# Rings of two, sixteen kept weight pieces, transposes on TensorE, row factors through DRAM, in an eight-core block kernel

**Profile.** One profiled execution on the slowest core, in us unless ns is written; L12 is line 12 of the kernel. 1 busy time (PEld: TensorE's weight loads), 2 busy tenths in 40 slices (PEclk: granted clock), 3 DMA queues, 4 the chain that ended last, 5 costly groups with the idle time before them and its releaser, 6 DMA issues.

```text
span 1418.4 us, 29710 instructions; the slowest of 8 cores (1397.6 to 1418.4 us)
## 1 busy us (share of the span) xinstructions
PE 1349.9 (95%) x7138; PEld 647.4 (46%) x7138; DVE 1064.7 (75%) x1928; ACT 909.3 (64%) x1649; POOL 384.6 (27%) x782
## 2 busy tenths in 40 slices
PE   6889999899999999999999999999999999999995
PEld 2344444444444444544445444444444444444442
DVE  5568888768786787877778877778887787777744
ACT  4677777656776656767666677656666666567712
POOL 4154434433343232322223221022112111011101
PEclk9999999999999999999999999999999999999998
DMA  9997999999999989998999858794687744766561
GB/s 191 184 145 115 160 170 184 155 173 167 208 179 173 200 166 217 205 202 201 221 236 195 227 171 247 200 206 104 211 223 174 215 148 146 195 178 171 157 198 60
DMA packets 149974, 258.00 MB, mean 182 GB/s; under 512 B 39984, under 2 KB 40112, under 8 KB 149808
## 3 DMA queue, kind: packets, MB, share of 16 engines
q0 software_dynamic: 49392, 89.94, 43.3%
q1 hardware_dynamic: 74304, 159.86, 36.4%
q10 hardware_dynamic: 26112, 6.30, 2.5%
HBM read 301.91 MB, written 37.75 MB: 239 GB/s over the span
## 4 chain that ended last, share of the span: by engine, by line
PE 74%; DMA 9%; issue 5%; DVE 5%; ACT 3%; POOL 1%; ACTq 1%; DVEq 0%; POOLq 0%; SPq 0%
PE PS L415 56%; PE PS L410 6%; PE PS L413 5%; DMA WF<-wpk 5%; DMA WR<-wpk 2%; PE PS L433 2%; PE PS L482 1%; DMA KTT<-KT 1%; PE PS L479 1%; PE PS L456 1%; PE PS L470 1%; POOL WF L1769 1%; DMA wbf<-WF 1%; PE PS L444 1%; ACT L684 1%
## 5 line engine op out<-in xcount | busy, mean ns | idle before, releaser
L415 PE MATMUL PS<-HT,WF 128*128 128x512 bf16 x3584 | 828.5, 380 | 8.7 <-DVE XR L1152 3.9
L415 PEld LDWEIGHTS PS<-HT,WF 128*128 128x128 bf16 x3584 | 343.4, 98 | 392.7 <-issue 18.9
L1769 POOL DMA_DIRECT2D WF<-wpk x305 | 168.9, 560 | 246.0 <-PE PS L415 159.8
L1811 POOL TENSOR_SCALAR SMALL<-SMALL 128x4 f32<-128x4 f32 (+1 forms) x101 | 23.5, 233 | 528.7 <-DVE SMALL L1269 404.8
L1168 DVE SCALAR_TENSOR_TENSOR XC<-XA,PAR,XC 128x512 f32<-128x512 f32 x192 | 134.6, 747 | 1.3 <-DVE MSK L1360 0.2
L415 PE MATMUL PS<-SGB,WF 128*128 128x512 bf16 x512 | 114.8, 383 | 2.3 <-DVE SGB L1297 2.3
L415 PE MATMUL PS<-SG,WF 128*128 128x512 bf16 x512 | 112.9, 379 | 0.1
L1269 DVE TENSOR_REDUCE SMALL<-JNK 128x4 f32<-128x512 f32 x64 | 43.8, 685 | 84.5 <-ACT JNK L758 84.5
L1813 POOL TENSOR_TENSOR SMALL<-SMALL,NHALF 128x4 f32<-128x4 f32 (+1 forms) x101 | 95.4, 944 | 15.0
L1204 DVE TENSOR_TENSOR_SCAN BB<-KEEP,BB 128x512 f32<-128x512 bf16 x64 | 78.3, 1223 | 18.9 <-ACT BB L684 18.9
L728 ACT ACTIVATE KTT<-PS 128x512 bf16<-128x512 bf16 x40 | 23.7, 592 | 90.6 <-PE PS L444 90.6
(11 more groups left out here) (136 smaller groups left out, 2248.2 us busy)
## 6 DMA issues: line engine op xcount, KB each, us to landing
WF<-wbf SPq DMA_DIRECT2D x335, 256.0 KB, 4.4
WF<-wpk POOLq DMA_DIRECT2D x305, 256.0 KB, 9.5
XR<-x SPq DMA_DIRECT2D x58, 512.0 KB, 7.8
wbf<-WF SPq DMA_DIRECT2D x80, 256.0 KB, 7.7
y<-XR SPq DMA_DIRECT2D x30, 512.0 KB, 6.0
HT<-xt POOLq DMA_DIRECT2D x28, 256.0 KB, 9.8
WR<-wpk POOLq DMA_DIRECT2D x8, 256.0 KB, 23.6
GA<-xt SPq DMA_DIRECT2D x2, 512.0 KB, 6.6
```

What stands on the lines that cost most here:

```text
L415: ins = pe.matmul(ps[:, :], W[0][:, k * 128:(k + 1) * 128], src, start=k == 0, stop=k == 7)
L1769: pool.dma_start(out=W[:, :], in_=dram["wpk"][p["k"]]).then_inc(sem, 16)
```

**Timings so far.**

| what | value |
| --- | --- |
| time, median of 3 runs | 1425.04 us (1421.34 to 1498.72) |
| the profiled execution: time | 1420.05 us |
| the profiled execution: span of its slowest core | 1418.4 us (cores: 1397.6 to 1418.4) |
| busy on that core: PE, DVE, ACT, POOL | 1349.9, 1064.7, 909.3, 384.6 us |
| granted TensorE clock, mean of each core | 0.988 to 0.995 of full speed |
| DMA moved | 258.00 MB |
| weight loads | WF from wbf 335, WF from wpk 305, WR from wpk 8; stores to wbf 80 |
| DMA transposes | KTT from KT 24, ONT from ONB 24 |

**Reference program.**

```python
h = rms_norm(x, norm_g[l])                       # row factors of h: 1/rms of each row of x
z = h @ w_in[l]                                  # (B,S,8192)
xa, ga, q, f_pre, i_in, gb, gm = jnp.split(z, SPLITS, axis=-1)
xa = causal_depthwise_conv(xa, conv_w[l], conv_b[l])
ya = rg_lru(xa, ...) * jax.nn.silu(ga)           # block-diagonal gates, then h_t = a_t h_{t-1} + u_t
out_a = ya @ proj_a[l]
f = lb + (1.0 - lb) * jax.nn.sigmoid(f_pre); k = 1.0 - f; qh = jax.nn.silu(q)
o = hgrn2_chunked(heads(qh), heads(k), heads(i_in), heads(jnp.log(f)))   # chunks of 64, carried state
yb = rms_norm(o, hg_norm_g[l]) * jax.nn.silu(gb)
out_b = yb @ proj_b[l]
g_a, g_b = jnp.split(jax.nn.sigmoid(gm + b_merge[l]), 2, axis=-1)
x = x + (g_a * out_a + g_b * out_b) @ w_out[l]
return rms_norm(x, final_norm_g)
```

**Change tried.** The rings XC (4), AA, MM and BB (3) become rings of two, GI (2) a single tile; waits follow. The WR pieces become 16 (one semaphore for each group of them), so 72 pieces stream. All keys and head outputs are turned by TensorE, and ONT and the DMA transposes go. DG, its float32 matmuls and ScalarE's copy into RB go; the 128x4 row factors are written to DRAM and read back as a 2 KB row for every partition of RB. The slots of the small operations are listed anew, one list for steps 4 to 30 in most places, where there were two (4 to 20, 21 to 30).

```diff
-DT = 5
...
-KEPT = {PIDX["i", g]: g for g in range(4)}
-KEPT.update({PIDX["wo", g]: 4 + g for g in range(4)})
+KEPT_PARTS = [[PIDX["i", g] for g in range(4)], [PIDX["wo", g] for g in range(4)], [PIDX["wo", g] for g in range(4, 8)],
+              [PIDX["q", 0]], [PIDX["f", 0]], [PIDX["q", 1]], [PIDX["f", 1]]]
+KEPT = {k: slot for slot, k in enumerate(k for part in KEPT_PARTS for k in part)}
+PART_OF = {k: n for n, part in enumerate(KEPT_PARTS) for k in part}
...
-        WR = ring("WR", 8, [128, 1024], BF16)
+        WR = ring("WR", len(KEPT), [128, 1024], BF16)
...
-        ONT = ring("ONT", 2, [128, 4, 128], BF16)
-        DG = ring("DG", 4, [128, 128], F32)
-        XC = ring("XC", 4, [128, TT], F32)
+        XC = ring("XC", 2, [128, TT], F32)
-        GI = ring("GI", 2, [128, TT], F32)
-        AA = ring("AA", 3, [128, TT], F32)
-        MM = ring("MM", 3, [128, TT], F32)
+        GI = sb("GI", [128, TT], F32)
+        AA = ring("AA", 2, [128, TT], F32)
+        MM = ring("MM", 2, [128, TT], F32)
-        BB = ring("BB", 3, [128, TT], F32)
+        BB = ring("BB", 2, [128, TT], F32)
...
             def gate_in(n):
                 act.wait_ge(s.bd, 2 * n + 1)
-                after(act, s.xg, n - 1)
+                after(act, s.xg, n)
...
             def gate_rec(n):
                 act.wait_ge(s.bd, 2 * n + 2)
-                after(act, s.h, n - 2)
+                after(act, s.h, n - 1)
...
             def turn_k(n):
-                if n // 8 < DT:
-                    pe.wait_ge(s.k, n + 1)
...
+                pe.wait_ge(s.k, n + 1)
+                if n == 0:
+                    pe.wait_ge(s.cst, 2)
+                else:
+                    pe.wait_ge(s.st[(n - 1) % 2], ST_END[n - 1])
+                for i in range(4):
+                    ins = pe.transpose(PS[6][:, :].bitcast(BF16)[:, CS[i]], KT[n % 3][:, CS[i]], IDB[:, :])
+                ins.then_inc(s.kt, 1)
...
             def keys(n):
-                else:
-                    act.wait_ge(s.k, n + 1)
-                    act.dma_start(out=L[:, :, :], in_=KT[n % 3][:, :], transpose=True).then_inc(s.dkt[n % 2], 16)
+                act.wait_ge(s.kt, n + 1)
+                act.activation(L[:, :, :].rearrange("p h d -> p (h d)"), PS[6][:, :].bitcast(BF16)[:, 0:512], AF.Copy).then_inc(s.ktt, 1)
...
-            def scale_rows(t, j):
-                pe.wait_ge(s.dg, 4 * (t - 1) + j + 1)
-                if j == 0:
-                    pe.wait_ge(s.aa, 8 * (t - 1) + 4)
-                pe.matmul(PS[4][:, CS[j]], ONF[:, :], DG[j][:, :], start=True, stop=True).then_inc(s.rbm, 1)
...
+            def rstd_out(t):
+                sp.wait_ge(s.rx, t)
+                sp.dma_start(out=dram["rstd"][t].rearrange("j p -> p j"), in_=SMALL[:, 0:4],
+                             allow_slow_non_contiguous=True).then_inc(s.rso, 16)
+
+            def rstd_in(t):
+                sp.wait_ge(s.rso, 16 * t)
+                sp.wait_ge(s.ht, 8 * t)
+                if t == 1:
+                    sp.wait_ge(s.evd, EVD["xa", 0, RAW - 1])
+                rows = dram["rstd"][t].rearrange("j p -> (j p)").unsqueeze(0).to_broadcast([128, TT])
+                sp.dma_start(out=RB[:, :], in_=rows).then_inc(s.rsi, 16)
...
+                    if ph == 2 and 0 <= t < NTILES - 1 and k == 0:
+                        rstd_out(t + 1)
+                    if ph == 2 and 0 <= t < NTILES - 1 and k == 2:
+                        rstd_in(t + 1)
```

More of the change, by code:

```diff
@@ L201, in one @@
             return es.enter_context(nc.semaphore(name))
-        self.dense, self.bd, self.kt, self.qk, self.kv, self.o, self.ot, self.ones, self.rbm = [
-            one("pe_" + n) for n in ("dense", "bd", "kt", "qk", "kv", "o", "ot", "ones", "rbm")]
+        self.dense, self.bd, self.kt, self.qk, self.kv, self.o, self.ot, self.ones = [
+            one("pe_" + n) for n in ("dense", "bd", "kt", "qk", "kv", "o", "ot", "ones")]
         self.eva, self.gi, self.aa, self.lnb, self.ax, self.sm, self.lm, self.mm, self.g3, self.eq, self.ek = [
@@ L219, in __init__ @@
         self.ld_par, self.ld_cst, self.ld_fng, self.ld_wx, self.ld_wa = [one("ld_" + n) for n in ("par", "cst", "fng", "wx", "wa")]
-        self.wr = [one("ld_wr%d" % i) for i in range(8)]
+        self.rso, self.rsi = one("st_rstd"), one("ld_rstd")
+        self.wr = [one("ld_wr%d" % i) for i in range(len(KEPT_PARTS))]
         self.w = {(r, i, q): one("w%s_%s%d" % (q, r, i)) for r, n in (("F", NF),) for i in range(n) for q in ("pool", "sp", "st")}
@@ L370, in weights_here @@
                     if p["ring"] == "R":
-                        if p["tile"] == g[1]:
-                            pe.wait_ge(s.wr[p["slot"]], 16)
+                        if p["tile"] == g[1] and p is PIECE_OF[g][-1]:
+                            pe.wait_ge(s.wr[PART_OF[p["k"]]], 16 * len(PIECE_OF[g]))
                     else:
@@ L452, in scores @@
                 after(pe, s.att, n)
-                if n % 2 == 0 and (n - 1) // 8 < DT:
+                if n % 2 == 0:
                     after(pe, s.yb, n)
@@ L485, in turn @@
             def turn(n):
[L487 to L495, removed]
-            def scale_rows(t, j):
-                pe.wait_ge(s.dg, 4 * (t - 1) + j + 1)
-                if j == 0:
-                    pe.wait_ge(s.aa, 8 * (t - 1) + 4)
-                pe.matmul(PS[4][:, CS[j]], ONF[:, :], DG[j][:, :], start=True, stop=True).then_inc(s.rbm, 1)
+                pe.wait_ge(s.onb, n + 1)
+                if n % 2:
+                    pe.wait_ge(s.yb, n)
+                else:
+                    pe.wait_ge(s.att, n + 2)
+                for i in range(4):
+                    ins = pe.transpose(PS[5][:, :].bitcast(BF16)[:, CS[i]], ONB[n % 2][:, i, :], IDB[:, :])
+                ins.then_inc(s.ot, 1)
             pe.wait_ge(s.ms, 2)
@@ L519, in pe_program @@
                         dense(g)
-                    if prev and 4 <= c < 21 and k == 0:
+                    if prev and c >= 4 and k == 0:
                         turn_k(prev[0])
@@ L565, in pe_program @@
[L565 to L568, removed]
+                    if prev and 4 <= c < 31 and k == 5:
+                        outputs(prev[0])
+                    if prev and c >= 31 and k == 5:
+                        outputs(prev[0])
+                    if prev and c >= 4 and k == 6:
+                        turn_k(prev[1])
                     if prev and c < 4 and k == 6:
@@ L580, in pe_program @@
                         gates(cur[0], 0)
-                    if prev and 4 <= c < 31 and k == 7:
+                    if prev and c >= 4 and k == 7:
                         scores(prev[1])
@@ L839, in act_program @@
                         state_in(prev[0], 1)
-                    if prev and 21 <= c < 31 and k == 3:
+                    if prev and c >= 4 and k == 3:
                         state_in(prev[1], 0)
@@ L899, in act_program @@
-                    if prev and 21 <= c < 31 and k == 7:
-                        turn(prev[0])
-                    if cur and c >= 31 and k == 8:
+                    if c == 35 and k == 7:
+                        out_sums(NTILES - 1, 1)
+                    if prev and 4 <= c < 31 and k == 8:
+                        state_in(prev[1], 1)
+                    if cur and c >= 4 and k == 8:
                         gate_in(cur[1])
+                    if prev and c >= 31 and k == 8:
+                        state_in(prev[1], 1)
@@ L1047, in act_program @@
+                    if cur and c < 4 and k == 15:
+                        mult_sq(cur[1])
+                        decay_g(cur[0])
+                        decay_q(cur[0])
+                    if cur and c >= 4 and k == 15:
+                        mult_exp(cur[0])
+                        decay_k(cur[0])
+                        decay_q(cur[0])
+                    if ph == 0 and 0 <= t < NTILES - 1 and 4 <= c < 31 and k == 16:
+                        row_sums(t + 1, 0)
                     if cur and c < 4 and k == 16:
@@ L1076, in act_program @@
-                    if cur and 21 <= c < 31 and k == 18:
-                        decay_k(cur[1])
+                    if c == 31 and k == 17:
+                        out_sums(NTILES - 2, 1)
+                    if cur and 4 <= c < 31 and k == 17:
+                        decay_q(cur[1])
+                    if cur and c >= 4 and k == 17:
+                        decay_g(cur[1])
+                    if ph == 0 and 0 <= t < NTILES - 1 and c < 4 and k == 18:
+                        row_sums(t + 1, 0)
@@ L1113, in act_program @@
-                    if ph == 0 and 0 <= t < NTILES - 1 and 21 <= c < 31 and k == 21:
-                        row_sums(t + 1, 1)
-                    if cur and 4 <= c < 21 and k == 21:
-                        keys(cur[0])
+                    if cur and c >= 4 and k == 20:
+                        decay_k(cur[1])
+                    if ph == 3 and 1 <= t < NTILES - 1 and 4 <= c < 31 and k == 21:
+                        out_sums(t - 1, 3)
```

(178 more changed lines are left out.)

1011 lines of the change are left out of this document (233 added, 778 removed).

**Forecast.** TensorE was taken to bound the kernel; transposes 18.7, less matmuls 9.3, their waiting 3.6 and saved waits 8, plus new waits 3, made +0.8 us. Forecast 1425 us, range 1404 to 1447 us.

**After the run.** Slower: a run takes 10.5% more time than it did.

The changed kernel takes 1571.6 and 1574.23 us in its undisturbed runs; the ratio to the kernel before is 1.1049, 95% interval 1.1011 to 1.1086. It is 10% slower. (In some executions one die runs at a lower clock and the time is longer, with either kernel; those are left out of every time and ratio from here on, so the median of all four runs, 1628.57 us, is not used, and the fourth experiment's 1491.8 us, which later expectations quote, is 1480.22 us here.)

A forecast was written before the change was run, and what follows sets the result against it.

The forecast's parts named there:

- The step that failed: Row factors' trip through DRAM: seldom on the path, as normalised rows are wanted a step later; no time given.
- The added transposes: On TensorE: 24 units of 8 transposes, 192 at 0.097 us each, add 18.7 us.
- The waits for weights: On TensorE: 12.8 us, lightened by streaming 72 pieces instead of 80; part of 15.1 us, 8 counted saved.
- the one for a DMA transpose: TensorE's wait of 2.3 us, part of the 15.1 us of which 8 us were counted as saved.
- The rings of two: Should cost little: a unit's conv begins where its predecessor's scan has already ended in VectorE's own order.
- The other side: Shorter rings and DRAM trip hold up VectorE; TensorE waits about 1 us in some 30 steps: 1455 us; slower 0.16.

The follow-up runs named there:

- the fourth experiment: Changed kernel with the normalisations moved to the fourth step and SyncE's read of the row factors to slot 14 of the third: 1480.22 us, ratio 1.0516.

**Why the prediction was wrong.**

The forecast was 1425 us, no change; the kernel went to about 1573 us, 10.5% slower. **The main cause is the trip of the row factors through DRAM.** With that alone undone (and one kept piece fewer, for space), the kernel took 1416.27 us, 0.9964 of before.

- **The step that failed** reads "The trip of the row factors is seldom on the path, since the normalised rows are wanted a step later." It looked at the last user of the rows, TensorE's products of the next tile, and not at the first reader: the normalisations stand in VectorE's fixed order from slot 5 of a tile's third step, ahead of work that TensorE needs in that same step. VectorE waited there 188.7 us in 7 waits, and TensorE 166.6 us behind it. The seven third steps hold 153.0 us of the 154.0 that the span grew. The old matmul spread was ready by that slot: before, VectorE waited for it 7.7 us in all.
- **The trip was given no duration.** Its store, 2 KB in 512 pieces of 4 bytes, landed after a median of 25.4 us and its read after 6.8 us, against some 5 slots of 2 us between the store's issue and the first reader. Written as 128 pieces of 16 bytes (which leaves the factors out of order) the store took 9.2 us and the kernel 1467.97 us, 1.0311 of before.
- **A second price was not seen:** the small store slows other transfers. With the reader moved a step later VectorE no longer waited for the factors, but the kernel still took 1504.08 us, 1.058 of before, since weights came late, above all in tiles 1 to 4 (40.8 us of TensorE's waiting). Taking SyncE out of its wait for the store as well (1480.22 us, 1.0516) or then putting the store on another queue (1485.62 us, 1.0447) did not mend that; cutting the number of pieces to a quarter did (1424.38 us, 1.0027). While the 512 pieces ran, in the kernel with reader and read later, all queues together moved 72 to 113 GB/s, where 163 to 242 stood just before; with the quarter of the pieces 128 to 239. So the loss is the reader's place and the 512 pieces together. By what mechanism the pieces slow the others stays open: their own packets took 0.2% of the engines' time.
- **What was right:** TensorE bounds the other steps, which sum to 1075.0 us before and 1076.7 after. The added transposes were put at 18.7 us and took 50.8 - 31.1 = 19.7 us. The waits for weights fell from 12.8 to 7.6 us and the one for a DMA transpose, 2.3 us, went: 7.5 us where 8 were counted. That is in part luck, since weights arrived while TensorE stood: with the trip undone, and one kept piece fewer, these waits were 9.5 us, so 5.6 us were saved. The rings of two were said to cost little; the run that undid only the trip bears that out for rings, transposes and lists together, not for each alone.
- **The other side** was named in the right place, VectorE held up by the trip, but at 1 us in each of some 30 steps (1455 us). It was some 22 us in each of seven: 153.0 / 7.

The clock is a consequence of the stops. In one of them the granted clock fell to 0.50 and the first eight matmuls after it took 3.49 us instead of 1.89; with the trip undone the cores are back at 0.990 to 0.996.

**What to carry to other kernels.**

Put a duration on every new round trip and look for its first reader in the order of each engine, since an engine that waits there holds everything behind it, whatever the last user's slack. A store of scattered 4-byte elements was dear here out of all proportion to its bytes, for itself and for other transfers; store each partition's row contiguously (and plan how it is read back in order), or spread small vectors with a matmul, which was still some 0.6% faster than the best trip tried. When a wait is moved off the path and the gain is half of what was due, look for a second resource that the same operation held.

**What the runs showed of the hardware.**

- A 2 KB store of 512 pieces landed after 25.4 us, one of 128 pieces after 9.2 us (medians of seven). From these two, an estimate of (25.4 - 9.2) / 384 = 42 ns of landing time a piece, beside this kernel's other transfers. Why a piece costs that was not tried.
- While the 512 pieces ran, the DMA engines moved 72 to 113 GB/s at a busy share of 0.83 to 1.04 (seven stores of the run with reader and read later), where 163 to 242 GB/s stood in the 16 us before each; with 128 pieces it was 128 to 239. On a queue of their own the seven small stores took 0.2% of the engines' time, so the share is that of other packets, which took longer. The share says that packets are under way, not that bytes move.
- The Trainium skill, DMA: Bandwidth & Descriptors, Specifications, states that transfers under 512 bytes make the engine read, modify and write. The runs fit that in direction (4-byte pieces dear, 16-byte pieces too, but fewer), and show no more of it.
- The Trainium skill, DMA: Bandwidth & Descriptors, Issuing engines are not separate DMA queues, says that all queues run on the same 16 engines. The traces agree: on ScalarE's queue the store still landed after a median of 28.3 us, and the kernel took 1.0447 of before against 1.0516 with overlapping intervals.
- The fit of the Trainium skill, DMA: Bandwidth & Descriptors, Anatomy of one DMA, of 2.0 us and bytes over 436 GB/s (given for GpSimd's path, where this store went by SyncE's queue) would make 2.0 us of this 2 KB store, an estimate from that page. Measured were 25.4 us with 512 pieces and 9.2 us with 128, and that decides.
